# A decoder layer on eight cores: bias lines made ahead, key remainders on VectorE, a listed order of work and 28 products on zeroes in front

## The diff under test

The bias lines are made from the inputs ahead of the launch, as an input in DRAM, and their products, copies and stores go. The identity matrix comes by a transfer of its own. Token tiles have 8 buffers instead of 4. The compression packs two pairs of tokens into one product, whose second half of rows is added back by a product with the identity. Key remainders come from one VectorE operation that reads PSUM. The order of all engines is one written list, with each search bit an entry in it, and some of the weight splits change engine. 28 bfloat16 products on a zeroed tile stand ahead of TensorE's first transpose. Some 128x1 operations on VectorE change form.

```diff
+N_WARM = 28
...
-    cmp_in = [a[name].reshape(JJ, P, HD).transpose(1, 0, 2).reshape(P, -1) for name in ("w_cmp_k1", "w_cmp_v1")]
+    cmp_in = [a[name].reshape(2, JH, P, HD).transpose(2, 1, 0, 3).reshape(P, -1) for name in ("w_cmp_k1", "w_cmp_v1")]
...
+    masked = np.full((1, 2 * NH), NEG, np.float32)
+    lines = np.concatenate([a["rel_bias"], masked])[const["buckets"]].T
+    return {"small": np.ascontiguousarray(small), "cmp_small": np.ascontiguousarray(np.concatenate(w2 + pos, axis=1)),
+            "lines": np.ascontiguousarray(lines)}
...
+ORDER = """
+root.0 scale.0 sq.0 high.dve.SM root.1 low.pool.SM.0 low.pool.SM.1 root.2 low.pool.SM.2 low.pool.SM.3 sq.1 scale.1
+x.0 sq.2 root.3 gains scale.2 sq.3 x.1 sm.0 scale.3 x.2 scale.4 root.4 sq.4 sq.5 scale.5 x.3 root.5 sm.1 x.4
+norm.sm.0 high.act.QI0 sq.6 low.dve.QI0.0 root.6 root.7 sm.2 x.5 sq.7 norm.sm.1 high.act.QI1 low.dve.QI0.1 norm.sm.2
+scale.6 low.pool.QI1.0 scale.7 tr.sm.0 sm.3 low.pool.QI1.1 qi.0 root.8 tr.sm.1 x.6 sq.8 tr.sm.2 low.pool.QI1.2
+norm.sm.3 sm.4 low.pool.QI1.3 low.pool.KC.0 scale.8 tr.qi.0 x.7 sigmoid sm.5 high.act.KC norm.sm.4 x.8 qi.1
...
+qa.1 low.dve.Z0.1 bit.16 tr.ks.3 norm.ks.4 tr.up.3 bit.15 norm.up.4 ks.5 tr.up.2 tr.ks.4 z.0 bit.14 up.5 bit.13
+low.dve.Z1.0 rows.qa.0 tr.qb.0 tr.up.4 norm.ks.5 high.act.Z1 low.dve.Z1.1 norm.up.5 low.dve.KW.0 ks.6 up.6
+high.act.KW norm.ks.6 norm.up.6 rows.qa.1 ks.7 bit.12 up.7 low.dve.KW.1 tr.qb.1 bit.11 tr.up.5 norm.ks.7 tr.ks.6
+bit.10 norm.up.7 z.1 tr.ks.5 kw.0 bit.9 kw.1 bit.8 norm.kw.0 tr.up.7 bit.7 bit.6 tr.up.6 bit.5 high.act.Z2
+low.pool.Z2.0 tr.ks.7 high.act.Z3 bit.4 low.pool.Z2.1 low.pool.Z2.2 norm.kw.1 kw.2 tr.qa.1 bit.3 norm.kw.2 kw.3
+norm.kw.3 low.pool.Z2.3 bit.2 tr.kw.1 kw.4 low.pool.Z3.0 tr.qa.0 norm.kw.4 bit.1 bit.0 kw.5 low.pool.Z3.1 tr.kw.0
+kw.6 kw.7 low.pool.Z3.2 norm.kw.5 tr.kw.2 norm.kw.6 z.2 norm.kw.7 tr.kw.3 tr.kw.6 tr.kw.7 tr.kw.4 tr.kw.5 select
+tr.z.0 z.3 tr.z.1 low.pool.Z3.3
+"""
...
-        N_XIN, X_AHEAD = 4, 2
+        N_XIN, X_AHEAD = 8, 2
...
                 load_x(0)
+                sp.dma_start(eye, c_line).then_inc(s_eye, 16)
                 sp.dma_start(g_bc, bass.AP(tensor=norm_g.tensor, offset=0, ap=[[0, P], [1, D]])).then_inc(s_gain_x, 16)
-                sp.dma_start(o_small[:, :], small).then_inc(s_small, 16)
                 load_x(1)
                 load_chunk(CH_SM)
-                sp.dma_start(oh, c_line).then_inc(s_oh, 16)
-                sp.dma_start(rel[0:N_BUCKETS, :], rel_bias).then_inc(s_oh, 16)
...
-                elif what == "tr" and n in low_no:
-                    pool.wait_ge(s_ta, act_read((what, n)))
-                    m = low_no[n]
-                    keys = key_dst(n)[HD:P]
-                    nc.gpsimd.tensor_tensor(keys.bitcast(F32R), low[HD:P, m % 2, :, 0:keys.shape[2]], keys,
-                                            ALU.subtract).then_inc(s_low, 1)
-                    pool.wait_ge(s_low, m + 1)
...
+                        tokens = bank[g * HD:(g + 1) * HD, :].rearrange("p (m j two) -> p j m two", j=JH, two=2)
+                        at = g * N_GRP + half * (N_GRP // 2)
+                        for two in range(2):
+                            last = nc.scalar.activation(kcT_raw[two * HD:(two + 1) * HD, v, :, at:at + N_GRP // 2],
+                                                        tokens[:, :, :, two], ACT.Copy)
...
-                    nc.scalar.activation(low[HD:P, m % 2, :, 0:w], src[HD:P], ACT.Copy, scale=gain[HD:P, g:g + 1])
...
+            def compress_second():
+                k = turn_of["compress", 0]
+                for v in range(2):
+                    act.wait_ge(s_tp, k + v + 1)
+                    nc.scalar.activation(kc_second[HD:P, v, :], turn_bank(k + v)[HD:P, 0:KC_W], ACT.Copy).then_inc(s_cme, 1)
...
+                elif unit in key_trs:
+                    g = {"kc": G_KC, "ks": G_KS, "kw": G_KW, "up": G_KA}[kind]
+                    keys = key_dst(unit)[HD:P]
+                    src = bank[HD:P, :].rearrange("p (m t) -> p m t", m=4)[:, 0:2, 0:keys.shape[2]]
+                    last = nc.vector.scalar_tensor_tensor(out=keys.bitcast(F32R), in0=src, scalar=gain[HD:P, g:g + 1],
+                                                          in1=keys, op0=ALU.mult, op1=ALU.subtract)
...
+            def search_bit(bit):
+                count(ALU.is_ge, cur.bitcast(F32), cnt, nkth)
+                link(nc.vector.tensor_scalar(drop, cnt, 0.0, float(1 << bit), ALU.is_lt, ALU.mult))
+                if bit:
+                    link(nc.vector.tensor_scalar(cur, cur, drop, 1 << (bit - 1), ALU.bitwise_xor, ALU.bitwise_or))
+                else:
+                    link(nc.vector.tensor_scalar(cur, cur, drop, None, ALU.bitwise_xor))
...
-            between_steps = {18: [("split", CH_QA0)], 17: [("split", CH_QA1)], 13: [("split", CH_Z0)], 9: [("split", CH_Z1)],
...
+            nc.vector.memset(junk[:, :, :], 0.0).then_inc(s_warm, 1)
...
-            def line(n):
-                if n == 0:
-                    pe.wait_ge(s_oh, 32)
-                    pe.wait_ge(s_ncst, 1)
-                k = turn_of["line", n]
-                turn_free(pe, k)
-                c, w = line_parts[n]
-                mm(turn_bank(k)[0:2 * NH, 0:w], rel[:, :], oh[:, c:c + w], start=True, stop=True).then_inc(s_tp, 1)
...
-                    for j in range(JJ):
-                        mm(turn_bank(k)[0:HD, 256:257], w1[:, v, j, :], posT[:, v, j:j + 1], start=(j == 0),
-                           stop=(j == JJ - 1))
-                    for j in range(JJ):
-                        last = mm(turn_bank(k)[0:HD, 0:2 * N_C], w1[:, v, j, :],
-                                  kcT_raw[:, v, :, 2 * j:2 * j + CMP_STRIDE * (N_C - 1) + 1:CMP_STRIDE],
-                                  start=(j == 0), stop=(j == JJ - 1))
+                    for j in range(JH):
+                        last = mm(turn_bank(k)[:, 0:KC_W], w1[:, v, j, :], kcT_raw[:, v, j, :], start=(j == 0),
+                                  stop=(j == JH - 1), skip_group_check=True)
...
+            def compress_add():
+                for v in range(2):
+                    bank = turn_bank(turn_of["compress", 0] + v)
+                    pe.wait_ge(s_cme, v + 1)
+                    one = eye[HD:P, HD:P]
+                    mm(bank[0:HD, 0:NG * N_GRP].rearrange("p (g c) -> p g c", g=NG)[:, :, 0:N_C], one,
+                       kc_second[HD:P, v, 0:NG * N_GRP].rearrange("p (g c) -> p g c", g=NG)[:, :, 1:N_GRP],
+                       start=False, stop=False, skip_group_check=True)
+                    mm(bank[0:HD, KC_W - 2:KC_W - 1], one, kc_second[HD:P, v, KC_W - 1:KC_W], start=False, stop=True,
+                       skip_group_check=True).then_inc(s_cma, 1)
...
+            pe.wait_ge(s_warm, 1)
+            for _ in range(N_WARM):
+                mm(ps[:, 3, 0:2 * P], junk[:, 0, :], junk[:, :, :].rearrange("p two c -> p (two c)"), start=True, stop=True)
...
```

More of the change, by code:

```diff
@@ L123 @@
 SMALL = {}
[L124 removed]
+for _name, _n in (("wup", 2 * NG * HD), ("gain", 7), ("rows", 1), ("seen", 1), ("bgate", 3 * NH)):
     SMALL[_name] = slice(sum(s.stop - s.start for s in SMALL.values()), sum(s.stop - s.start for s in SMALL.values()) + _n)
@@ new lines @@
+EVENTS = {"sq": "square_x", "root": "root_x", "scale": "scale_x", "x": "x", "norm": "norm", "tr": "tr", "out": "out",
+          "rest": "rest", "high": "high", "low": "low", "score": "score", "bit": "bit", "gate": "gate", "search": "search",
+          "select": "select", "sigmoid": "sigmoid", "pos": "pos", "cmp": "compress", "add": "compress_add",
+          "cmpout": "compress_out", "rows": "q_rows", "gains": "q_gains"}
+CHUNK_NAMES = "SM QI0 QI1 KC QB0 QB1 KS QA0 QA1 Z0 Z1 KW Z2 Z3 O0 O1 O2 O3".split()
@@ new lines, in event @@
+def event(word):
+    what, *args = word.split(".")
+    what = EVENTS.get(what, "unit " + what)
+    if what in ("high", "low"):
+        return what, (args[0], CHUNK_NAMES.index(args[1]), *map(int, args[2:]))
+    if what.startswith("unit"):
+        return "unit", (what.split()[1], int(args[0]))
+    if len(args) == 2:
+        return what, (args[0], int(args[1]))
+    return what, int(args[0]) if args else 0
+ORDER = """
+root.0 scale.0 sq.0 high.dve.SM root.1 low.pool.SM.0 low.pool.SM.1 root.2 low.pool.SM.2 low.pool.SM.3 sq.1 scale.1
@@ L371, in hybrid_layer @@
[L371 to L378, removed]
@@ L390, in hybrid_layer @@
[L390 to L406, removed]
@@ L514, in hybrid_layer @@
         events += [("pv", k) for k in range(len(chunks) - PV_LAG, len(chunks))]
-        for n, job in zip(range(N_OUT), (6, 10, 14, 20)):
-            events.insert(events.index(("qk", job)) + 1, ("split", CH_O0 + n))
         OUT_B = N_OUT * CW // BANK
@@ L752, in _ @@
             pool.wait_ge(s_pick, 1)
-            for what, n in events:
-                if what == "split" and n in LOW_POOL:
-                    pieces += [(n, piece) for piece in range(POOL_PIECES)]
-            for piece in pieces:
```

(10 more changed lines are left out.)

313 lines of the change are left out of this document (127 added, 186 removed).

## The program it belongs to

```python
def reference(x, rel_bias, norm_g, w_in, ..., w_out):   # x: 1 x 1024 x 1024 float32
    h = rms_norm(x, norm_g)
    (q_a, c_kv, q_idx, k_idx, w_idx, z_a, q_b, k_cmp, v_cmp, k_slc, v_slc,
     k_win, v_win, g_b, z_b) = jnp.split(h @ w_in, PROJ_SPLITS, axis=-1)
    k_a, v_a = jnp.split(rms_norm(c_kv, kv_norm_a) @ w_kv_up_a, 2)
    # group A: an indexer scores all earlier keys, the 256 best are attended
    score = einsum('bqh,bqhs->bqs', w_idx, relu(q_idx . k_idx)); sel = top_k(score, 256)
    o_a = softmax(q_a . k_a[sel] + bias_a[t5_bucket(dist)]) @ v_a[sel]
    # group B: compressed, selected and windowed keys, mixed by sigmoid gates
    blocks = k[32 tokens, every 16] + pos_emb
    k_c = rms_norm(gelu(blocks @ w1) @ w2); v_c likewise
    o_b = g0 * attend(k_c, v_c) + g1 * attend(k_slc, v_slc) + g2 * attend(k_win, v_win)
    return x + concat(o_a * silu(z_a), o_b * silu(z_b)) @ w_out
```

## The kernel as it stood

| what | before |
|---|---|
| time, median of 2 runs | 315.37 us (314.04 to 316.71) |
| the profiled execution's own time | 316.08 us |
| span of its slowest core, core 0 | 314.1 us (the other cores 299.9 to 309.8) |
| busy: PE, DVE, ACT, POOL | 274.6, 188.1, 178.1, 140.6 us |
| the same, 0 to 217 us (projection, compression, search) | 187.2, 137.3, 137.5, 108.4 us |
| the same, 217 to 315 us (attention, output) | 87.4, 50.8, 40.6, 32.2 us |
| PE busy, core 0, 121 to 218 us | 83.7 of 97 us |
| start of the first products of the projection (L1301) on the chain | 28.59 us |
| mean granted clock of TensorE, core 0 | 0.935 |

### Its profile

One profiled execution on the slowest core, in us unless ns is written; L12 is line 12 of the kernel. 1 busy time (PEld: TensorE's weight loads), 2 busy tenths in 40 slices (PEclk: granted clock), 3 DMA queues, 4 the chain that ended last, 5 costly groups with the idle time before them and its releaser, 6 DMA issues.

```text
span 314.1 us, 5412 instructions; the slowest of 8 cores (299.9 to 314.1 us)
## 1 busy us (share of the span) xinstructions
PE 274.6 (87%) x1884; PEld 244.9 (78%) x1884; DVE 188.1 (60%) x403; ACT 178.1 (57%) x514; POOL 140.6 (45%) x181
## 2 busy tenths in 40 slices
PE   0279999999999999977887997995798999999966
PEld 0126799997778898976886996994588999779966
DVE  0374464514499994396939957793775266965231
ACT  3245598835399422538799857946953255553200
POOL 1201278960007850277743638797999202700000
PEclk9999999999999879999999897997995589999978
DMA  7993713553021401813440171999200003000001
GB/s 128 286 311 123 213 68 82 160 160 104 0 81 61 130 0 16 255 25 111 134 137 0 27 243 20 207 221 315 93 0 0 3 1 134 2 1 2 2 0 67
DMA packets 16838, 30.79 MB, mean 98 GB/s; under 512 B 1323, under 2 KB 13371, under 8 KB 15755
## 3 DMA queue, kind: packets, MB, share of 16 engines
q1 hardware_dynamic: 16812, 30.45, 34.5%
HBM read 29.75 MB, written 0.70 MB: 97 GB/s over the span
## 4 chain that ended last, share of the span: by engine, by line
PE 62%; ACT 13%; POOL 10%; DVE 5%; issue 5%; DMA 4%; SPq 1%; POOLq 0%; DVEq 0%; ACTq 0%
PE ps L1301 17%; PE ps L1454 9%; PE ps L1297 7%; PE ps L1428 5%; PE ps L1401 5%; PE ps L1356 4%; PE ps L1441 4%; DMA rel<-in_rel_bias 4%; PE ps L1240 3%; POOL ssq L652 2%; PE ps L1262 2%; ACT w_high L779 2%; ACT nat L839 2%; PE ps L1331 2%; POOL kw L731 2%
## 5 line engine op out<-in xcount | busy, mean ns | idle before, releaser
L684 POOL TENSOR_TENSOR w_low<-w_raw,w_high 128x512 fp32r<-128x512 f32 x40 | 53.0, 1326 | 31.4 <-ACT w_high L779 28.5
L1301 PE MATMUL ps<-w_high,ht_parts 128*128 128x256 f32 (+1 forms) x384 | 53.6, 295 | 1.2 <-ACT nat L839 1.2
L1301 PEld LDWEIGHTS ps<-w_high,ht_parts 128*128 128x128 f32 x384 | 49.5, 202 | 3.1 <-ACT nat L839 1.7
L1040 DVE TENSOR_SCALAR_CACHE_REDUCE selmask<-score,topk_state 128x1024 bf16<-128x1024 f32 x33 | 44.0, 1333 | 0.8
L971 ACT ACTIVATE attention<-attention,nmax 128x63 f32<-128x63 f32 (+4 forms) x22 | 15.9, 725 | 22.0 <-DVE nmax L1187 21.9
L1301 PE MATMUL ps<-w_high,hq_parts 128*128 128x256 f32 (+1 forms) x160 | 23.2, 301 | 5.3 <-ACT nat L839 5.3
L1301 PE MATMUL ps<-w_low,ht_parts 128*128 128x256 f32 (+1 forms) x192 | 26.9, 283 | 0.0
L1301 PEld LDWEIGHTS ps<-w_high,hq_parts 128*128 128x128 f32 x160 | 21.4, 204 | 6.7 <-ACT nat L839 6.3
L766 ACT ACTIVATE junk<-ps 128x64 bf16<-128x64 f32 (+2 forms) x74 | 16.5, 240 | 16.4 <-PE ps L1301 15.9
L1008 DVE TENSOR_TENSOR w_low<-w_raw,w_high 128x1024 fp32r<-128x1024 f32 (+1 forms) x14 | 18.3, 1348 | 11.4 <-ACT w_high L779 11.2
L779 ACT ACTIVATE w_high<-w_raw 128x2048 fp32r<-128x2048 f32 x11 | 21.1, 1927 | 6.8 <-DMA w_raw<-in_w_chunks 6.8
(11 more groups left out here) (178 smaller groups left out, 633.5 us busy)
## 6 DMA issues: line engine op xcount, KB each, us to landing
w_raw<-in_w_chunks SPq DMA_DIRECT2D x16, 1024.0 KB, 7.3
x_in<-in_x SPq DMA_DIRECT2D x8, 512.0 KB, 4.8
attention<-line_dram SPq DMA_DIRECT2D x8, 256.0 KB, 7.9
w<-in_w_cmp SPq DMA_DIRECT2D x1, 1024.0 KB, 5.5
wo_raw<-in_w_chunks SPq DMA_DIRECT2D x1, 1024.0 KB, 4.7
w_raw<-in_w_narrow SPq DMA_DIRECT2D x1, 896.0 KB, 13.9
attention<-line_dram SPq DMA_DIRECT2D x4, 192.0 KB, 7.7
g_bcast<-in_norm_g SPq DMA_DIRECT2D x1, 512.0 KB, 7.6
```

The lines of the kernel that those rows point to most:

```text
L684: nc.gpsimd.tensor_tensor(lo.bitcast(F32R), raw, hi, ALU.subtract).then_inc(s_wlo_pool, 1)
L1040: link(nc.vector.tensor_scalar(selmask[:, :], score, at, start, op, ALU.add, accum_out=into))
L1301: last = mm(bank[:, 0:w.shape[1]], h.bitcast(F32R), w, start=begin, stop=end)
```

## A guess before measuring

TensorE was taken to bound most of the kernel, idle only at the start and where keys are normalised. 315.4 - 8 - 9.5 - 6 - 1 = 290.9, plus 1 us for a lower clock: 292 us, between 284 and 303.

## Measured

Faster: a run takes 9.4% less time than it did.

The changed kernel takes 285.64 us (median of 11 runs, 284.5 to 287.3) against 316.55 us for the kernel before (10 runs, 313.97 to 317.93) on the same chip; ratio 0.9056, 95% interval 0.9016 to 0.9096. The profiled execution took 286.53 us.

What follows compares the result with a forecast made beforehand.

Steps and rivals of the forecast that it cites:

- the terms ahead of the attention stage: Before attention: savings of 8 us at the start, 9.5 us in the compression and 6 us late in the projection.
- Start, 8 us by bias lines gone: Kernel start: without bias table wait and bias-line products, first products start near 21 us instead of 28.6; 8 us saved.
- The 28 products, a further 1 or 2 us unless the idle time undoes it: Ahead of the first transposes: TensorE begins slowly, so 28 products in front may win a further 1 or 2 us.
- Compression, 9.5 us: Compression, 17.7 us where TensorE never rests: two token pairs per product leave half the products, about 8 us; 9.5 saved.
- Middle, 6 us for shorter remainders and 6 of 13 idle us back: Late projection, 121 to 218 us: one VectorE operation replaces ScalarE's copy and GpSimd's subtraction; 6 of 13 idle us back.
- Attention, 1 us, and 1 us back for a lower granted clock: Attention stage nearly unchanged, 1 us saved by shorter 128x1 operations; 1 us added for a lower clock under denser work.
- the clock's term: Whole kernel: denser work lowers the granted clock, adding 1 us to the forecast.
- The other side, 316 us, VectorE holding TensorE: Transposes and search: loaded VectorE delays some 25 key tiles 1 us each, search ends late; 0.05 within 2%, 0.02 slower.

## Review

### Why the time fell inside the predicted range, and where the sum was off

The kernel went from 316.55 to 285.64 us, ratio 0.9056. Three causes make it, and two of them are shown by runs. The first is work taken off TensorE, the bias-line products and three quarters of the compression: with these two alone the kernel has 0.9535 of the time, 14.7 of 316.4 us. All that was added to them brings it to 0.9056, another 15.2 us, and this has two parts. One is a pair that works only together, the key remainders on VectorE and the new list, which is worth about 5 us ahead of the attention stage. The other lies inside that stage: it lost a late stretch at half clock, which had made it 8 to 9 us longer on the slowest core. This part does not belong to the pair, as every kernel with the small remaining parts of the change (8 token buffers, another form of the 128x1 operations) has it, with either list, with the remainders in either place, and with or without the 28 products.

The pair shows up to the first maximum of the attention stage, where VectorE first needs the selection, as a median of eight cores: 203.0 us with lines and compression alone, 210.0 with the rest of the change but the old order, 209.0 with the rest of the change but the remainders on GpSimd, 198.4 with both. Each half alone costs 6 to 7 us there, and together they win 4.6. (In total each half alone still gains, 1.9 us with the old order at 0.9474 and 5.7 us with GpSimd at 0.9355, because both of these kernels have the shorter attention stage.) The reason is in the waits. With the old order VectorE reaches the selection late, and TensorE waits 14.4 us for it. With GpSimd subtracting, GpSimd comes late with everything else: TensorE waits 7.1 us for a weight remainder and 10.4 us for normalised tiles. With both, those waits are at most 1.5 us each, and one of 6.3 us is left ahead of attention.

The prediction said 292 us, 284 to 303, and over 2% faster with a chance of 0.93. The time lies within it, partly by luck: the terms ahead of the attention stage added up to 23.5 us, and the slowest core gained 21.5 there; the attention stage was counted at nothing (1 us won, 1 us lost), and the slowest core gained 8.6 in it. Its terms, one by one:

- **Start, 8 us by bias lines gone.** It said that the first products could start near 21 us instead of 28.6. They started at 19.71 on the slowest core. Bias lines as an input alone bring 7.1 us and first products at 22.5; the list, with narrow weights split on GpSimd, brings them to 19.0 to 19.3. This step held.
- **The 28 products, a further 1 or 2 us unless the idle time undoes it.** They won nothing: 5.5 us of idle time follow them, and the first eight transposes took 1.94 us with them and 1.94 us without. The kernel without them took 287.13 us, ratio 0.9071 against 0.9056, with intervals that overlap. The term is nothing that can be measured.
- **Compression, 9.5 us.** The work that went was 12.8 us and not 9.5: two halves of 8.83 us became 4.9 us in all. The prediction halved the number of products at their old pace. But the old ones read 126 columns 16 elements apart, 215 ns each (6.87 us for 32), and the new ones read 130 columns side by side, 117 ns each (3.75 us for 32). The Trainium skill (SBUF — State Buffer, Door 1: The DMA port swizzle) says that reads which cross to a new line of 16 bytes each time pay for it, which is 4 float32 elements; the pace agrees with this, though no run changed the stride alone. The old pace was the same 213 ns at a granted clock of 1.00 and of 0.75 (two halves on core 1), while the new products, at 1.00 as a rule, slowed to 163 ns where the clock fell to 0.69; so the old ones were held up by something other than the clock. In time the compression brought 7.6 us when it was added to the bias lines; a wait of 2.5 us came ahead of it, and that is part of the difference. The term was too small for the work and too large for the time.
- **Middle, 6 us for shorter remainders and 6 of 13 idle us back.** The size held: idle time among the key tiles fell from 13.3 to about 6 us, and the pair brought the first maximum 4.6 us forward. The price of a remainder was misread: 1108 ns was a mean of eight of which the median took 740 ns and the longest 2744, beside the selection's scan on VectorE. It takes 503 ns now. What failed is that the gain was put down to the remainders by themselves. With the old order it is a loss of 7.0 us at the first maximum, since VectorE then has 86 of 108 busy us in the middle and comes late with the search; it was the list that placed each bit where no tile waits, and the last z unit behind the selection (that last step alone is 4.4 us).
- **Attention, 1 us, and 1 us back for a lower granted clock.** This was the largest miss. The slowest core's attention stage went from 93.7 to 85.1 us, 8.6 of its 30.1 us. The prediction priced the shorter 128x1 operations by VectorE's time, and the clock's term had the wrong sign. Before, core 0 spent 237 to 253 us at a granted clock of 0.50, busy from 240 to 250 without a gap; in the changed kernel every core has half clock around the wait at the start of the stage, and none has a late stretch. The likely cause is the form of the 128x1 operations, which the prediction counted at 1 us. VectorE's product of a softmax sum by its gate took a mean of 411 ns and up to 1.23 us before, and 195 ns after; TensorE stood 1.10 us behind such a product, and the half clock set in there. In the four kernels with the old form, 30 of 32 cores wait for such an output tile 14 to 19 us into the stage, and 15 of the 30 fall to 0.50 there for 3 to 20 us; in the seven with the new form none of 56 cores waits there and none falls. **This is read from traces: no run changed the form alone, and why only half of the waiting cores fall stays open.** The wait of 6.3 us that TensorE now has ahead of the stage is neither needed nor enough. Filled with products to 4.0 us on the slowest core and 1.5 us on two others, the time stayed at 285.98 us and the stage at 84.3. Added to the kernel with lines and compression alone, a wait of 3.1 to 6.0 us gave 300.51 instead of 301.6 us, which can't be told apart, and three cores still fell, one of them behind 6.0 us.
- **The other side, 316 us, VectorE holding TensorE.** It did not happen in the changed kernel, but it is real and depends on the bits' places. With the bits alone put back to their old places in the new list, twelve in a row held a weight split back, TensorE waited 17.1 us, and the kernel took 308.44 us. In the changed kernel VectorE has little room left either, 86 of 91 us in the middle.

The sum missed by 6.4 us: 8.6 us in the attention stage that no term held, less 2 us by which the terms ahead of it were too large.

### What to carry to other kernels

Moving work from one helper engine to another and reordering the lists of both are one change: up to the attention stage each alone cost 6 to 7 us here and both together won 5, so neither should be dropped for a poor result by itself. When work goes to the engine that also runs a long search, cut the search into single steps, place them between the short pieces that others wait for, and keep some work of the bound engine behind the search's end. In a product on TensorE look at the spacing of the columns it reads as well as at the number of products. Compare the slowest core's stages with the median core's before pricing a stage, and where a core stands at half clock in it, look at TensorE's short waits just ahead. A 128x1 operation on a helper engine is worth more than its time if such a wait hangs on it.

### What the runs showed of the hardware

- TensorE's products with a moving operand of 126 columns at 16 elements' distance ran at 213 to 215 ns each, at a granted clock of 1.00 and of 0.75 alike; 130 adjacent columns ran at 112 to 117 ns at 1.00, and at 163 ns at 0.69.
- In the kernel before, a core could be at a granted clock of 0.50 while TensorE was busy for 10.00 of 10.00 us, and another core with the same work stood at 1.00. In the 18 us ahead (220 to 238 us) TensorE was busy for 14.15 us, and its longest wait was 1.13 us.
- Products in front of an idle stretch won nothing: 28 products took 5.32 us, and after 5.49 us of idle time eight transposes took 1.94 us, the same as with nothing ahead of them.
- Before its first change the recorded clock says little: eight transposes took 1.94 us at a recorded 1.00 in the kernel before and at a recorded 0.50 in the changed one.
- GpSimd's subtraction of 64x256 takes 0.74 us as a median, also beside the search's counting passes, but it took 2.74 us when it ran beside the selection's scan. In the kernel before, the remainders by tile (ns: least, median, most), and the two engines' timelines there:

```profile
L731 POOL TENSOR_TENSOR kw<-key_low,kw x8: 723/740/2744, 198.2 to 219.4; 64x256 fp32r<-64x256 f32 x8
```

```profile
206.33 0.74 POOL L731 TENSOR_TENSOR kw<-key_low,kw 64x256 fp32r<-64x256 f32 x1
208.58 2.74 POOL L731 TENSOR_TENSOR kw<-key_low,kw 64x256 fp32r<-64x256 f32 x1
...
208.50 2.29 DVE L1083 TENSOR_TENSOR_SCAN causal<-selmask 128x1024 f32<-128x1024 bf16 x1
210.83 1.58 DVE L1084 SCALAR_TENSOR_TENSOR selmask<-causal,topk_state,selmask 128x1024 bf16<-128x1024 f32 x1
```

  The Trainium skill (GPSIMD Engine Reference, Specifications) says that GpSimd shares its interfaces to SBUF with VectorE, and that VectorE instructions in a 2-port mode or with two SBUF inputs contend for them. The overlap agrees with it, though no run moved the scan.
- In the other direction, VectorE's two-input operations on 128x1 columns take 142 ns as a median but up to 1230 ns, and the long ones end with a GpSimd subtraction that is under way: 232.03 + 1.08 and 231.82 + 1.27 end together in the kernel before, and so do 234.05 + 1.08 and 233.85 + 1.27. The changed kernel has the multiplication as a TENSOR_SCALAR with the gate as its scalar, which takes 192 to 198 ns every time. The product by the gate by tile (before, then after), with two pairs of the timeline before between them:

```profile
L1147 DVE TENSOR_TENSOR rsum<-rsum,gateT x24: 133/142/1230, 224.8 to 276.1; 128x1 f32<-128x1 f32 x24
...
232.03 1.08 DVE L1147 TENSOR_TENSOR rsum<-rsum,gateT 128x1 f32<-128x1 f32 x1
234.05 1.08 DVE L1147 TENSOR_TENSOR rsum<-rsum,gateT 128x1 f32<-128x1 f32 x1
...
231.82 1.27 POOL L684 TENSOR_TENSOR w_low<-w_raw,w_high 128x512 fp32r<-128x512 f32 x1
233.85 1.27 POOL L684 TENSOR_TENSOR w_low<-w_raw,w_high 128x512 fp32r<-128x512 f32 x1
```

```profile
L1108 DVE TENSOR_SCALAR rsum<-rsum,gateT x24: 192/195/198, 203.9 to 246.1; 128x1 f32<-128x1 f32 x24
```

  The same holds for the search's 128x1 step, 158 to 1140 ns before (mean 383) and 214 to 216 after: 11.5 us of VectorE became 6.4. The Trainium skill names such contention for VectorE instructions with two SBUF inputs (GPSIMD Engine Reference, Specifications). These rows agree with it, though no run kept GpSimd still beside the old form.
